# An encoder layer on eight cores: the DFT reload ahead of the tables, and tables laid out per partition

**Profile.** One profiled execution on the slowest core, in us unless ns is written; L12 is line 12 of the kernel. 1 busy time (PEld: TensorE's weight loads), 2 busy tenths in 40 slices (PEclk: granted clock), 3 DMA queues, 4 the chain that ended last, 5 costly groups with the idle time before them and its releaser, 6 DMA issues.

```text
span 1262.8 us, 19703 instructions; the slowest of 8 cores (1249.7 to 1262.8 us)
## 1 busy us (share of the span) xinstructions
PE 1203.5 (95%) x6128; PEld 564.2 (45%) x6128; DVE 700.2 (55%) x1133; ACT 474.9 (38%) x818; POOL 318.8 (25%) x406
## 2 busy tenths in 40 slices
PE   5799689999999999998999999999998999999997
PEld 0254344444444455545444444444443444444443
DVE  0384285554857668857556355445554663564544
ACT  1384232233323458845423432334232333332322
POOL 0131022461131232201721311312225413122111
PEclk9899899999999999999999999999999999999999
DMA  8999696325465278844430331413326315124121
GB/s 272 257 256 149 169 156 145 100 84 167 138 178 195 75 239 270 272 148 128 97 110 24 109 110 62 138 42 96 97 76 141 122 45 145 59 83 118 51 84 67
DMA packets 91123, 166.59 MB, mean 132 GB/s; under 512 B 39818, under 2 KB 52490, under 8 KB 89870
## 3 DMA queue, kind: packets, MB, share of 16 engines
q1 hardware_dynamic: 80606, 138.98, 35.4%
q0 software_dynamic: 9120, 17.96, 9.5%
q10 hardware_dynamic: 1296, 8.40, 2.0%
HBM read 143.41 MB, written 31.47 MB: 138 GB/s over the span
## 4 chain that ended last, share of the span: by engine, by line
PE 86%; DMA 8%; DVE 2%; POOL 1%; issue 1%; ACT 1%; ACTq 0%; SPq 0%; POOLq 0%; DVEq 0%
PE ps L702 43%; PE ps L621 13%; PE ps L814 6%; PE ps L820 6%; PE ps L505 6%; PE ps L712 5%; DMA arena<-w_ada 3%; DMA arena<-Gd 2%; PE ps L462 2%; DMA arena<-xA 1%; PE ps L515 1%; DMA Gd<-arena 1%; DMA arena<-xB 1%; PE ps L758 1%; PE ps L780 1%
## 5 line engine op out<-in xcount | busy, mean ns | idle before, releaser
L702 PE MATMUL ps<-arena 128*128 128x512 bf16 x2688 | 606.9, 381 | 5.4 <-ACT arena L806 3.5
L702 PEld LDWEIGHTS ps<-arena 128*128 128x128 bf16 x2688 | 262.7, 98 | 321.6 <-issue 16.5
L806 ACT ACTIVATE arena<-ps 128x512 bf16<-128x512 f32 x192 | 112.1, 595 | 243.4 <-PE ps L702 203.9
L825 POOL TENSOR_TENSOR arena<-arena 128x512 bf16<-128x512 bf16 x84 | 112.7, 1341 | 295.5 <-DVE arena L823 295.4
L621 PE MATMUL ps<-arena 128*128 128x512 bf16 x768 | 171.3, 379 | 0.4 <-DVE arena L823 0.4
L817 DVE TENSOR_TENSOR arena<-ps,arena 128x512 bf16<-128x512 f32 x96 | 66.2, 690 | 189.9 <-PE ps L814 187.5
L635 ACT ACTIVATE arena<-arena 128x1024 bf16<-128x1024 f32 x48 | 50.7, 1057 | 217.8 <-DVE arena L631 217.7
L408 POOL TENSOR_TENSOR stat<-stat,eps_sb 128x1 f32<-128x1 f32 (+1 forms) x114 | 28.8, 253 | 391.4 <-ACT arena L635 290.4
L421 ACT ACTIVATE arena<-arena 128x1024 bf16<-128x1024 f32 x96 | 101.3, 1055 | 69.0 <-DMA arena<-xB 45.5
L427 DVE TENSOR_SCALAR arena<-arena,stat 128x1024 bf16<-128x1024 f32 x96 | 84.7, 909 | 69.3 <-POOL stat L410 69.1
L621 PEld LDWEIGHTS ps<-arena 128*128 128x128 bf16 x768 | 75.1, 98 | 91.1 <-issue 1.5
(11 more groups left out here) (76 smaller groups left out, 930.6 us busy)
## 6 DMA issues: line engine op xcount, KB each, us to landing
arena<-xB SPq DMA_DIRECT2D x96, 512.0 KB, 4.5
arena<-xA SPq DMA_DIRECT2D x48, 512.0 KB, 6.8
yu<-arena SPq DMA_DIRECT2D x48, 512.0 KB, 2.8
arena<-w_ada SPq DMA_DIRECT2D x24, 512.0 KB, 5.2
arena<-w_in POOLq DMA_DIRECT2D x9, 1024.0 KB, 16.4
arena<-w_ada ACTq DMA_DIRECT2D x8, 1024.0 KB, 23.9
Gd<-arena SPq DMA_DIRECT2D x48, 128.0 KB, 5.4
arena<-Gd SPq DMA_DIRECT2D x12, 512.0 KB, 8.6
```

What stands on the lines that cost most here:

```text
L702: S.pe([lambda e, kc=kc: e.matmul(ps[b][:], lhsT=w_in_sb[:, sec, kc, col:col + 128], rhs=tb.hT[:, kc, :], start=(kc == 0), stop=(kc == 7)) ...
L806: S.op("act", lambda e, b=b, so=so: e.activation(out=bv(so, 512), in_=ps[b][:], func=AF.Sigmoid), reads=[("ps", b)], writes=gk(so, 1024))
L825: S.op("pool" if dmc < 7 else "dve", lambda e: e.tensor_tensor(out=tb.mg[:, dmc, :], in0=tb.mg[:, dmc, :], in1=bv(sl[1], 512), op=ALU.add) ...
```

**Starting point.**

| | before |
|---|---|
| time, median of 3 runs | 1262.79 us (1261.84 to 1263.67) |
| profiled execution, its own time | 1264.34 us |
| its span on the slowest core (4) | 1262.8 us |
| spans of the eight cores | 1249.7 to 1262.8 us |
| PE busy, share of the span | 1203.5 us, 95% |
| DVE, ACT, POOL busy | 55%, 38%, 25% |
| chain that ended last: PE, DMA | 86%, 8% |
| of that, reload of G; store of G | 2%; 1% |

**Task.**

```python
h = rmsnorm(x, norm_g) * (1 + scale) + shift        # shift, scale, gate = silu(c) @ w_ada + b_ada
a, ga, u, v, gb, ma, mb = split(h @ w_in)
# Fourier: real part of the 2-D DFT over positions and group channels, then a map per group
y_a = (einsum(fft2(a).real, w_fmix) + b_fmix) * silu(ga)
# spatial gate: positions mixed inside chunks of 128
v = layernorm(v, ln_g, ln_b)
y_b = u * (einsum(w_s, v) + b_s) * silu(gb)
merged = sigmoid(ma) * (y_a @ w_pa) + sigmoid(mb) * (y_b @ w_pb)
y = rmsnorm(x + gate * (merged @ w_out), final_g)
```

**Patch.** In the program's order the small tables (`late_tabs`) move from ahead of the load of E and of G's four quarters (`s3_begin`) to behind them and behind the two V sections, which issue nothing on the SP queue. Four tables that were read from one row of device memory with a partition stride of zero are laid out by the host as 128 equal rows, and each partition reads its own row. Sizes in on-chip memory and the products stay as they are.

```diff
-    b_adaG = din("b_adaG", [D])
+    b_adaG = din("b_adaG", [128, D])
-    ln_b = din("ln_b", [512])
+    ln_b = din("ln_b", [128, 512])
-    b_s = din("b_s", [512])
-    final_g = din("final_g", [D])
+    b_s = din("b_s", [128, 512])
+    final_g = din("final_g", [128, D])
...
     def final_tab():
-        S.dma("sp", [lambda e: e.dma_start(out=fg_bc, in_=dram_ap(final_g, 0, [[0, 128], [1, D]]))], "s_tb3", writes=["fg"])
+        S.dma("sp", [lambda e: e.dma_start(out=fg_bc, in_=final_g.ap())], "s_tb3", writes=["fg"])
...
-        tab(lnb_f, dram_ap(ln_b, 0, [[0, 128], [1, 512]]))
-        tab(bs_bc, dram_ap(b_s, 0, [[0, 128], [1, 512]]))
+        tab(lnb_f, ln_b.ap())
+        tab(bs_bc, b_s.ap())
...
     def gate_bias(n, k):
-        S.dma("sp", [lambda e: e.dma_start(out=fv(XS[k], 1024)[0:n, :], in_=dram_ap(b_adaG, 0, [[0, n], [1, D]]))],
+        S.dma("sp", [lambda e: e.dma_start(out=fv(XS[k], 1024)[0:n, :], in_=b_adaG.ap()[0:n, :])],
...
     pair = (T0, TB1)
-    late_tabs()
     s3_begin(1)
     A.fe(5)
     for tb in pair:
         v_section(tb)
+    late_tabs()
     silu_section(T0, SEC["GB"], T0.sgb, T0.b)
```

More of the change, by code:

```diff
@@ L1273 @@
         "w_pa": blk(rows_k(w_pa, 4)), "w_pb": blk(rows_k(w_pb, 4)), "w_out": blk(rows_k(w_out, 8)),
-        "b_adaT": f(b_ada[:2 * D].reshape(16, 128).T), "b_adaG": f(b_ada[2 * D:]),
+        "b_adaT": f(b_ada[:2 * D].reshape(16, 128).T), "b_adaG": f(np.tile(b_ada[2 * D:], (128, 1))),
         "norm_gT": f(norm_g.reshape(8, 128).T),
         "wfm": f(w_fmix.transpose(1, 0, 2).reshape(128, 512)),
-        "b_fmixT": f(b_fmix.T), "ln_gT": f(sgu_ln_g.reshape(4, 128).T), "ln_b": sgu_ln_b,
+        "b_fmixT": f(b_fmix.T), "ln_gT": f(sgu_ln_g.reshape(4, 128).T), "ln_b": f(np.tile(sgu_ln_b.reshape(1, 512), (128, 1))),
         "w_sT": f(w_s[:, kp][:, :, kp].transpose(2, 0, 1).reshape(128, 512)),
-        "b_s": f(b_s[:, kp].reshape(512)), "final_g": final_g,
+        "b_s": f(np.tile(b_s[:, kp].reshape(1, 512), (128, 1))), "final_g": f(np.tile(final_g.reshape(1, D), (128, 1))),
     }
```

**Forecast.** The prediction took TensorE as bound by a transfer, G's reload. Queue end near 142 us plus 3 to 4 us competition put table products near 145, not 152.02 us: about 7 us gained, 1256 us, range 1249 to 1262 us.

**Outcome.** Change in run time: -0.82%.

The changed kernel takes 1252.23 us (median of 4, 1251.42 to 1254.05) against 1262.82 us before in the same comparison: a ratio of 0.9918, 95% interval 0.9901 to 0.9936, so 10.6 us less.

What follows compares the result with a forecast made beforehand.

Steps and rivals of the forecast that it cites:

- the whole 11.80 us wait can go, the first G lands near 122 us: TensorE after the projections: with the tables out of its way, G's first quarter lands before it is wanted, removing 11.80 us.
- the tables now come last, and their consumer can only start near 140 us if all has landed: Table products on TensorE, at 152.02 us before: start near 140 us only if all G quarters and tables have landed.
- the queue ends near 142 us, with 3 to 4 us for the competition of the weight loads, so the table products start near 145 us: Queue of G and tables: end near 149 us, less 6 to 8 us for layout; competition allowance puts products near 145.
- it priced the last three quarters of G by their bytes, 8 us: Reload of G: at E's pace its last three quarters need about 8 us after 140.60, ending the queue near 149 us.
- the broadcast tables, spread over partitions, run at E's pace and save 6 to 8 us together: Loads of b_s and ln_b: spread over partitions and at E's pace, they save an estimated 6 to 8 us together.
- weights and G starve each other, 1266 us: Strongest way to lose: tables land after 152 us, next weight loads start late, time 1266 us; slower had chance 0.06.

**Why the prediction was right, and which term was off.**

The prediction was 1256 us within 1249 to 1262 us, faster with a chance of 0.81; the kernel went from 1262.82 to 1252.23 us, so direction and range held and the gain, 10.6 us against about 7 us forecast, was undersized. The steps of the forecast were right in kind: the wait goes, a smaller one appears at the tables. The size is partly luck, since the terms below err in opposite directions.

**The main cause.** The first reloaded quarter of G no longer stands behind some 0.9 MB of tables in its queue, whose packets share the DMA engines with the weight loads. TensorE had waited for that quarter 8.06 us in the mean of the eight cores, 11.80 us on the slowest; after the change it waits on none, and the table products come 9.15 us earlier in the mean. The new order alone, with the tables still broadcast from one row, took the whole wait away and the kernel to 1255.50 us, against 1263.41 us for the kernel before on that chip. The layout alone halved the wait, to 3.99 us, and gave 1257.54 us. The two do not add up, since both act on one wait.

**Forecast: the whole 11.80 us wait can go, the first G lands near 122 us.** Right. On core 4 it landed at 119.4 us, and TensorE took it at 123.84 us without waiting.

**Forecast: the tables now come last, and their consumer can only start near 140 us if all has landed.** Right in kind. A wait for the last table appeared, 1.10 us in the mean and 2.54 us at most, which is what the wait for G turned into. The layout works on this new wait: side by side on one chip the whole change waited 0.30 us for the tables and the order alone 2.51 us, and they took 1252.64 and 1255.72 us. That consumer, the table products, reads only cosC, sinC and wfm; it waits for b_s because all seven tables are counted on one semaphore. With ln_b and b_s behind G and counted apart it waited for no table, on three cores though b_s had not landed; this was not tried together with the whole change.

**Forecast: the queue ends near 142 us, with 3 to 4 us for the competition of the weight loads, so the table products start near 145 us.** This term was too large, and it is the main reason that the forecast gain was too small. Counted from the first V projection, which stood at 101.0 us in the trace that the forecast was made from, 145 us means 44 us; measured were 38.5 us in the mean, and at most 40.0 us. The forecast took the tables' work as the same wherever it stands in the queue, less a saving for the layout. But the time from the landing of the first table to that of the last fell from 18.9 to 6.1 us, because at the end of the queue the weight loads are done: on core 1 the last of them landed at 130.4 us and the first table at 132.3 us, and their queue, which had 67.1% of the engines while the tables landed before, has no packet from 131 to 139 us. The order alone brought it to 7.6 us; with the tables in front and two weight loads put off it was 9.5 us. The competition that the forecast added at the end was in truth left behind there. The count also started too late: it priced the last three quarters of G by their bytes, 8 us, and on core 4 before they took 5.4 us, from 140.3 to 145.7 us.

**Forecast: the broadcast tables, spread over partitions, run at E's pace and save 6 to 8 us together.** Oversized: with the tables left in front, the layout shortened the landing of the two by 4.2 us, and the wait for G by 4.07 us, in the mean. They did not reach E's pace by bytes: laid out, b_s took 3.05 us for 256 KB, and E in the kernel before 3.2 us for 528 KB.

**Not in the sum: the clock.** After the long wait TensorE ran below full speed: on core 4 the granted clock was 0.70 over the ten microseconds of the wait and 0.79 over the next ten, means of stretches that mix 1.2 and 2.4 GHz; without the wait core 1 shows 1.00 throughout. The work from the first use of G to the table products took 11.82 us in the mean before and 9.80 us after, besides waits, so some 2 us of the gain are clock. The Trainium skill, "TensorE: Matmul & The Clock Gate", section "What's actually happening", says that the throttled clock is the default and that activity releases it; the trace agrees, with 0.79 behind the idle stretch and 1.00 where there is none.

**Forecast: weights and G starve each other, 1266 us.** It did not come about, but the mechanism is real: with two weight loads put behind the V projections, they met the later quarters of G, and core 4 waited 4.61 us for the second quarter. In the changed kernel that quarter landed 6.8 us behind the first in the mean, the next two 1.6 and 1.8 us, and it came only 0.2 to 1.9 us ahead of its use: that no later quarter is waited for is a narrow result.

The rest is small and was not followed up: behind the first merge the cores took 1.2 us longer in the mean than before.

**What to carry to other kernels.**

In a queue that shares its engines with bulk loads, first count what stands ahead of the transfer that an engine waits for, and issue what is wanted later behind it; here the tables were wanted some 10 us later than the first quarter of G, and were cheap once the weight loads had gone. A transfer that is moved is to be priced for the traffic at its new place: the tables' 18.9 us became 6.1 us. Loads that are counted on one semaphore are waited for together, needed or not. Two repairs that act on one wait are not summed, and what remains of the second shows up at the next wait in line.

**What the runs showed of the hardware.**

**Beside the weight loads, tables cost by the row rather than by the byte.** In the kernel before, from 100 to 145 us on core 4, wfm has 256 KB and the next two tables 2 KB each, all over 128 partitions. The SP queue (start, us) and then the DMA view (KB, us to landing):

```profile
101.95 0.55 SPq L338 DMA_DIRECT2D arena<-wfm  x1
102.55 0.50 SPq L338 DMA_DIRECT2D bfm_sb<-b_fmixT  x1
103.09 0.47 SPq L338 DMA_DIRECT2D lng_sb<-ln_gT  x1
```

```profile
arena<-wfm SPq DMA_DIRECT2D x1, 256.0 KB, 14.6
...
bfm_sb<-b_fmixT SPq DMA_DIRECT2D x1, 2.0 KB, 16.0
lng_sb<-ln_gT SPq DMA_DIRECT2D x1, 2.0 KB, 18.4
```

They land at 116.6, 118.6 and 121.5 us: each 2 KB table takes 2 to 3 us of the queue, as much as a table of 256 KB. The means over the cores are 2.42, 1.81 and 2.60 us, and with two weight loads put off 0.58, 0.61 and 0.80 us. Read in the order of issue from the count that the tables share, these figures are rough, but the packets bear them out: the trace has 256 of 16 bytes, one for each of the 128 rows of the two small tables, which took 22 ns each on core 4 and yet started over 8.8 us, from 114.0 to 122.8 us, 1.3 us past the landing read above; on core 1 after, behind the weight loads, they started within 3.1 us, from 131.7 to 134.8 us. Two loads with landings of their own point the same way: beside the weight loads E, 528 KB in 128 rows, took 3.2 us behind b_s before, and the second quarter of G, 512 KB in 512 rows, 6.8 us behind the first after (means). The Trainium skill, "DMA: Bandwidth & Descriptors", section "Queues, rings and completion order", says that each DMA engine takes turns between the queues packet by packet; a price by the packet that follows the other queue's traffic fits that, though no run here counted the turns.

**A row read 128 times is slower than 128 rows.** At the same place in the queue, under the same weight loads, ln_b took 4.36 us behind its forerunner when broadcast from one row and 2.55 us when laid out, b_s 5.40 and 3.05 us. The single packets show it too: those of 2 KB of these two tables took 181 ns in the mean when broadcast and 106 ns when laid out, while those of wfm, as large, took 114 ns in both kernels. What makes it so was not tried.

**Left open.** The last table, b_s, lands 2.4 us behind ln_b in the changed kernel, while ln_b, with as many bytes and rows, lands 0.9 us behind the one ahead of it. The trace cannot tell how much of this is b_s: only the last step of the shared count stands for the landing of every table.
